# Eight-core hybrid decoder block: another order of the first stage's steps, two later loads, and a gate moved behind its loop

### What does this kernel compute?

```python
h = rms_norm(x, g_pre_mix)                       # x: (1, 16384, 1024) f32
z = h @ w_in                                     # q, k, v | glu_in | z_ga, z_gc
y_attn = dilated_attention_mixer(q, k, v, rel_bias_table, w_attn_out)
# conv mixer: u * sigmoid(gate) -> causal depthwise conv, width 31 -> layer norm -> silu -> product
y_conv = conformer_conv_mixer(glu_in, b_glu, w_dw, b_dw, g_ln, b_ln, w_conv_out, b_conv_out)
merged = sigmoid(z_ga) * y_attn + sigmoid(z_gc) * y_conv
x = x + rms_norm(merged @ w_mix_out, g_post_mix)
x = x + rms_norm(swiglu_ffn(rms_norm(x, g_pre_ffn), w_ffn_in, w_ffn_out), g_post_ffn)
```

### Which lines change?

In the three lists of `own_order`, `g13` of TensorE comes before `t16`; on ScalarE `e12` comes before `g02`, the squares of tiles 16, 17 and 18 stand before `g12`, `g03` and `g13`, and `e16` follows `g13`; on VectorE the copies `e7`, `e9`, `e13`, `e15` and the scales 16, 17, 18 stand earlier among the products. The loads of the GLU weights of groups 2 and 3 are issued after the powers of tiles 13 and 16 (7 and 15 before), the first two loads of taps after the load of tile 16 (11 before). `first_gate(e, 0)` runs after the loop over the groups of attention, not in its third group from the end. No operation is added or taken away.

```diff
@@ -364,11 +364,11 @@
     def own_order(self, engine):
 
         text = {
-            "PE": "t0 t1 t2 t3 g00 t4 t5 g10 t6 t7 g01 t8 t9 a11 t10 t11 b11 g02 t12 t13 a12 t14 t15 b12 g03 t16 g13 g0h g1h",
-            "ACT": "s0 s1 s2 e0 s3 e2 s4 s5 g00 e4 s6 s7 g10 e6 s8 s9 s10 s11 g01 e8 e10 s12 s13 g11 s14 s15 g02 e12 "
-                   "e14 g12 s16 g03 e16 g13 g0h g1h s17 s18 s19",
-            "DVE": "s0 s1 s2 e1 s3 e3 o s4 s5 g00 e5 s6 s7 g10 e7 s8 s9 s10 s11 g01 e9 e11 s12 s13 g11 s14 s15 g02 e13 "
-                   "e15 g12 s16 g03 g13 g0h g1h s17 s18",
+            "PE": "t0 t1 t2 t3 g00 t4 t5 g10 t6 t7 g01 t8 t9 a11 t10 t11 b11 g02 t12 t13 a12 t14 t15 b12 g03 g13 t16 g0h g1h",
+            "ACT": "s0 s1 s2 e0 s3 e2 s4 s5 g00 e4 s6 s7 g10 e6 s8 s9 s10 s11 g01 e8 e10 s12 s13 g11 s14 s15 e12 g02 s16 "
+                   "e14 g12 s17 g03 s18 g13 e16 s19 g0h g1h",
+            "DVE": "s0 s1 s2 e1 s3 e3 o s4 s5 g00 e5 s6 s7 e7 g10 s8 s9 s10 e9 s11 g01 e11 s12 s13 g11 s14 e13 s15 g02 e15 "
+                   "s16 g12 g03 s17 g13 s18 g0h g1h",
         }[engine]
         out = []
         for word in text.split():
@@ -468,7 +468,7 @@
             self.pA_load(e, n)
         for n in range(6, 22):
             self.pA_load(e, n)
-            if n == 11:
+            if n == 16:
                 taps(0)
                 taps(1)
         spread(0)
@@ -528,8 +528,8 @@
         e.wait_ge(*tk.at("nhalf"))
         for n in range(17):
             power(n)
-            if n in (0, 1, 7, 15):
-                load_wg((0, 1, 7, 15).index(n))
+            if n in (0, 1, 13, 16):
+                load_wg((0, 1, 13, 16).index(n))
         e.wait_ge(*tk.at("mask", NPH - 2))
         for q in range(4):
             self.pA_weights(e, 0, q)
@@ -1261,12 +1261,11 @@
                     self.ln_sigmoid(e, self.ln_item[gi])
                 for u, k in work[2 + i:3]:
                     self.p2_evac_scalar(e, u, k)
-            if G == NG - 3:
-                self.first_gate(e, 0)
             for hp, k in NORM_AT.get(G, ()):
                 self.norm_reciprocal(e, hp, k)
             for u, k in work[3:]:
                 self.p2_evac_scalar(e, u, k)
+        self.first_gate(e, 0)
         self.first_gate(e, 1)
         for hp, k in NORM_AT.get(NG, ()):
             self.norm_reciprocal(e, hp, k)
```

### What does the profiler show before the change?

The page is one execution under the profiler, slowest core; times in us unless marked ns, Lnnn a source line. Parts: engine busy times, 40 slices in busy tenths (PEclk is TensorE's granted clock), DMA queues, the critical chain, the costliest instruction groups (busy, mean ns, idle before and its releaser), DMA issues.

```text
span 1339.5 us, 24908 instructions; the slowest of 8 cores (1336.1 to 1339.6 us)
## 1 busy us (share of the span) xinstructions
PE 1302.3 (97%) x9116; PEld 716.5 (53%) x9116; DVE 672.5 (50%) x774; ACT 537.4 (40%) x870; POOL 367.1 (27%) x427
## 2 busy tenths in 40 slices
PE   5799999999999999999999999999999999999997
PEld 2355556776776776766444444444444444444443
DVE  5689992465665665667644447832212432221222
ACT  4555433466676676677411124621112322111111
POOL 2468851073263274150000004511101110000000
PEclk9999999999999999999999999999999999999999
DMA  9666842333244243467351206259743114444111
GB/s 244 177 168 165 182 134 67 48 86 68 45 111 84 45 100 72 82 133 197 85 85 16 32 1 179 105 95 157 126 79 63 63 48 79 76 71 75 31 48 63
DMA packets 65416, 126.86 MB, mean 95 GB/s; under 512 B 5633, under 2 KB 40465, under 8 KB 65170
## 3 DMA queue, kind: packets, MB, share of 16 engines
q0 software_dynamic: 21344, 51.91, 24.8%
q1 hardware_dynamic: 42514, 68.13, 16.0%
q10 hardware_dynamic: 1440, 5.24, 1.3%
HBM read 154.54 MB, written 22.63 MB: 132 GB/s over the span
## 4 chain that ended last, share of the span: by engine, by line
PE 91%; DMA 3%; DVE 2%; issue 2%; ACT 1%; POOL 1%; DVEq 0%; ACTq 0%; SPq 0%; POOLq 0%
PE ps L320 69%; PE ps L1791 11%; PE ps L1462 4%; PE ps L1163 3%; PE ps L1138 2%; DMA hT_halo<-w_gate 2%; DMA xin<-x_own 1%; PE ps L1780 1%; DVE xsp L791 1%; PE ps L576 1%; PE ps L1673 1%; POOL stat L500 0%; ACT junkp L682 0%; DVE wcv L775 0%; DVE uT L810 0%
## 5 line engine op out<-in xcount | busy, mean ns | idle before, releaser
L320 PE MATMUL ps<-h2T,wf 128*128 128x512 bf16 x1408 | 304.2, 379 | 0.0
L320 PEld LDWEIGHTS ps<-h2T,wf 128*128 128x128 bf16 x1408 | 137.8, 98 | 166.1
L1844 DVE TENSOR_TENSOR aT<-sgf,ps 128x512 bf16<-128x512 f32 x88 | 60.5, 687 | 237.2 <-PE ps L320 237.2
L320 PE MATMUL ps<-hT_own,wq 128*128 128x512 bf16 x768 | 175.4, 379 | 0.1
L1808 ACT ACTIVATE sgf<-ps 128x512 f32<-128x512 f32 x88 | 52.5, 597 | 245.0 <-PE ps L320 245.0
L1791 PE MATMUL ps<-wf,aT 128*128 128x512 bf16 x660 | 144.1, 379 | 0.0
L1360 DVE SCALAR_TENSOR_TENSOR tmp<-ps,bias 128x1024 f32<-128x1024 f32 x96 | 113.0, 1218 | 53.2 <-PE ps L1138 52.6
L320 PE MATMUL ps<-hT_own,wglu 128*128 128x512 bf16 (+1 forms) x640 | 122.5, 346 | 4.3 <-DVE hT_own L799 2.3
L320 PE MATMUL ps<-hT_own,hT_halo 128*128 128x512 bf16 x512 | 116.4, 379 | 1.8 <-ACT bias L1214 0.9
L320 PEld LDWEIGHTS ps<-hT_own,wq 128*128 128x128 bf16 x768 | 71.8, 98 | 81.5 <-issue 3.0
L320 PE MATMUL ps<-wq,hT_own 128*128 128x128 bf16 x1536 | 105.5, 221 | 0.0
(11 more groups left out here) (161 smaller groups left out, 1771.1 us busy)
## 6 DMA issues: line engine op xcount, KB each, us to landing
wf<-w_f POOLq DMA_DIRECT2D x55, 512.0 KB, 6.4
wq<-w_qkv POOLq DMA_DIRECT2D x12, 768.0 KB, 9.4
xin<-x_own SPq DMA_DIRECT2D x16, 512.0 KB, 8.5
x<-x_own SPq DMA_DIRECT2D x16, 512.0 KB, 17.9
y<-x SPq DMA_DIRECT2D x15, 512.0 KB, 2.6
bias<-bias SPq DMA_DIRECT2D x12, 512.0 KB, 6.0
xin<-x_halo ACTq DMA_DIRECT2D x10, 512.0 KB, 6.0
u_d<-uT SPq DMA_DIRECT2D x8, 520.0 KB, 4.7
```

The source lines that it names most:

```text
L320: ins = e.matmul(out, l, r, start=(start and i == 0), stop=(stop and i == len(pairs) - 1))
L1844: e.tensor_tensor(out=self.aT[:, j, qq * 512:(qq + 1) * 512], in0=self.sgf[n % 2][:, :], in1=self.bank[self.p6_pair(n) + 1][:, :], op=ALU. ...
```

### How fast was the old version?

| what | before |
|---|---|
| median of 3 runs | 1382.22 us (1342.9 to 1528.97) |
| the profiled execution's own time | 1341.41 us |
| span of its slowest core, core 5 | 1339.6 us |
| spans of the 8 cores | 1336.1 to 1339.6 us |
| TensorE busy (PE) | 1302.3 us, 97% |
| VectorE, ScalarE, GpSimd busy | 672.5, 537.4, 367.1 us |
| share of TensorE in the chain that ended last | 91% |

### What happened to the run time?

New time over old: 1.0039, so close to no change.

The changed kernel is slower by a little: 1348.52 us (median of 6 runs, 1347.72 to 1350.2) against 1345.01 us of the kernel before, ratio 1.0039 with a 95% interval of 1.0025 to 1.0053. The ratio stands a little above that of the two medians because some runs of the kernel before were disturbed and are left out of it.

What follows compares the result with a forecast made beforehand. The prediction took TensorE, busy 97% of the span, as the bound, with savings only from its idle time in the first 72 us and the gate: 1341.4 - 5.7 + 1.5 - 0.3, about 1337 us, range 1329 to 1380 us.

Steps and rivals of the forecast that it cites:

- The later loads come well ahead of their use; I count nothing.: Later weight loads: still issued some 10 us ahead of use, leaving the DMA queues to the tiles; counted as nothing.
- I take 1.5 us back: GpSimd's weights start about 6 us earlier and may slow VectorE's copy of tile 15 or scale 16; 1.5 us against the gain.
- The transposes wait 1.05 us and 2.17 us for copies of tiles 9 and 13.: TensorE's waits for VectorE's copies: with copies moved ahead, the 1.05 us vanishes and about 1.5 us of the 2.17 us.
- Group 1's last product goes ahead of tile 16's transposes, so the whole 3.2 us goes.: TensorE's 3.20 us wait for tile 16's scale: group 1's last product goes first, needs nothing that late; all 3.2 us saved.
- GpSimd's earlier weights may slow VectorE's copy of tile 15 or scale 16; the strongest way to the other side is that they hold up these and group 1's products by 2 us each, 1344 us.: GpSimd's earlier weights hold up VectorE's tile 15 copy, scale 16 and group 1's products, 2 us each: 1344 us.
- The moved gate gives 0.3 us.: Gate moved: 1.3 us off ScalarE at 621.6 us, before TensorE's 0.92 us wait; 0.3 us counted, as a gate-weight transfer follows.
- The three named waits: TensorE's waits in the first 72 us, for copies of tiles 9 and 13 and tile 16's scale; 5.7 us saved together.

### Why was the prediction wrong?

The forecast was 1337 us, 4 us faster than the 1341.4 us of the profiled execution before; measured was a ratio of 1.0039 (1.0025 to 1.0053), some 5 us slower. That lies inside the range of 1329 to 1380 us, which was that wide only for the spread of the times before; the direction was wrong.

**The main cause.** The change put GpSimd's issue of a weight load (0.62 us) directly ahead of its four tensor operations that build the convolution weights, and in that order VectorE's scale of tile 16, an elementwise product with both tensor operands in SBUF, got in between none of the four: it took 10.23 us, against 3.24 us before, when it got in after the first. VectorE's list also had a product right behind the scale, so TensorE waited 7.17 us for a PSUM buffer, and its clock was granted at half over nearly all of the next product, which took 6.33 us where such a product takes 3.62 us at full clock. With that one load issued behind tile 15's power again and all else as changed, the scale took 2.65 us and the kernel 1339.60 us, ratio 0.9992 (0.9982 to 1.0001). With the three lists changed alone, so that no load stood there either, the ratio was 0.9988 (0.9978 to 0.9998).

**"The later loads come well ahead of their use; I count nothing."** This is the step that failed. Nothing waited for the loaded weights, as forecast. The cost was in where GpSimd's issue of the load stood among its own operations. The price of the collision ("I take 1.5 us back") was read from the one row that showed it, 3.24 us for a 1.28 us scale, and taken as what a collision costs. It was the cost of waiting for one piece of 2.35 us; four such pieces stood in a row (10.29 us for the four in the kernel before), and the bound should have been taken from their sum.

**"The transposes wait 1.05 us and 2.17 us for copies of tiles 9 and 13."** The second wait fell to 0.65 us, the 1.5 us gained as forecast. The first was to vanish and did not: on core 5 it became one of 0.99 us for the scale of tile 11, as with the copy early the scale is what comes last.

**"Group 1's last product goes ahead of tile 16's transposes, so the whole 3.2 us goes."** Mis-sized. Where the scale wasn't held (the three lists changed alone, or with the load put back), the wait for the scale was gone, but a new one of 2.47 us stood ahead of the halo columns, for ScalarE's copy of tile 16, which that product used to cover: of the 3.2 us some 0.7 us went. Putting TensorE's transposes back ahead of the product did not help (2.92 us, and 1342.43 us against 1341.75 us, both with the convolution weights built only behind the scale of tile 18), because ScalarE's list holds the copy behind that product's sigmoid.

**"GpSimd's earlier weights may slow VectorE's copy of tile 15 or scale 16; the strongest way to the other side is that they hold up these and group 1's products by 2 us each, 1344 us."** The right engine and the right direction, and the time came out still longer. But the mechanism was another: the copy (0.69 us) and the products (1.12 to 1.16 us beside the pieces) weren't slowed at all, one operation waited for four pieces, and there was no condition for when it would be four.

**"The moved gate gives 0.3 us."** The wait that it names went as forecast: the 0.92 us for ScalarE near 627 us is gone on every core. A wait for the gate weights' transfer stands a little later, 0 to 1.12 us over the cores before and 0 to 2.26 us in the changed kernel. From the last sigmoid of group 7 to the first product with `w_conv_out` the profiled executions took (means of eight cores) 444.9 to 445.1 us in the three kernels with the gate in place, 444.4 to 444.6 us in four with it moved, and 445.3 us in the changed kernel. So it gave some 0.5 us in four kernels and nothing in the one that the forecast was for; each figure is from one execution.

**The sum without the failed step.** With the three lists alone changed, the first sigmoid of group 2 came 3.8 us earlier (mean of the cores), near the 4 us forecast, but in part by luck. The three named waits were to give 5.7 us; on core 5 they went from 6.42 to 4.00 us, the new one counted, so they gave 2.4 us. Of the 1.5 us set against them nothing was taken, since no wait of TensorE for the slowed scale was left. And the sum had no term for the clock: between 20 us and that sigmoid TensorE idled 2.8 us less (mean of the cores), and it ran 3.4 us at half clock where it had run 5.5 us, which by estimate gives the other 1.1 us. The metric kept less still: over the timed runs behind the ratio the mean span of the cores was 1334.4 us against 1337.6 us, but the slowest core's fell only from 1339.3 to 1337.7 us. Why the slowest core keeps less of the gain stays open.

What stays open is what in GpSimd lets VectorE in between two operations in one case and not in the other. The runs show that a DMA issue right ahead decides it (with it, the scale waited for all pieces left on every core of two kernels; without it, for one piece on every core of four); they don't show how. A load issued by another engine at that point wasn't tried.

### What carries over to other kernels?

An operation of VectorE that reads two operands from SBUF and comes up beside a row of GpSimd tensor operations may wait for one of them or, with a DMA issue right ahead of the row, for all: take the sum of the row as the bound, and put nothing behind it in VectorE's list that TensorE needs soon. Moving a DMA issue on GpSimd's queue moves more than the transfer: look at what stands right behind it. And when a product is taken out from between a transpose and its use, look at what else it covered, here a copy of 1.9 us on a third engine.

### What did the runs show of the hardware?

VectorE's scale (f32 from SBUF with a second f32 operand in SBUF) took 1.28 us alone. Beside GpSimd's pieces it ended only behind one: after 1.58 to 3.24 us when it waited for the piece in progress, after 6.85 to 10.23 us when it was kept out to the end of the fourth. In the first case the next piece took 1 us longer (four in 10.3 us), in the second the four ran in 9.32 us. VectorE's products with one operand in PSUM ran at 1.12 to 1.16 us inside the same stretches, and at 1.11 to 1.16 us over the whole kernel. The Trainium skill says in "SBUF — State Buffer", section "SBUF: two separate sides", that VectorE with two SBUF inputs and a GpSimd operation that reads SBUF take turns at a shared pair of ports, that whichever starts first has it "for the whole instruction", and that the other blocks. The trace agrees where no DMA issue stood right ahead: the scale waited for the piece in progress, and the next piece for the scale. Where one did, the scale waited for the other pieces too, up to four, and there the measurement decides.

The clock of TensorE was granted at half, 1.2 GHz, from 60.9 to 71.1 us on core 5 of the changed kernel, after it had been idle since 58.4 us, and again for 3.4 us from 74.5 us, after the 2.47 us wait. Before the change the same stretch had one such time of 3.4 us, from 65.7 us. So the wait of 7.17 us cost some 2.7 us more in the product that followed it (6.33 us against 3.62 us).
